# Second mixer of a two-block model: its gate blocks and both branch projections as sums of seven block products

### Which function is being tuned?

```python
def second_block(x, ...):
    h = rms_norm(x, norm1_g[l])
    z = h @ w_in[l]                              # 1024 -> 4608 columns
    u_pool, u_lru, u_gate = z[..., :o1], z[..., o1:o2], z[..., o2:o3]
    g_a = jax.nn.sigmoid(z[..., o3:o4])          # 1024 columns
    g_b = jax.nn.sigmoid(z[..., o4:])            # 1024 columns
    y_a = pooling_mixer(u_pool, pool_w[l], pool_scale[l]) @ proj_a[l]     # 512 -> 1024
    y_b = rglru_mixer(u_lru, u_gate, conv_w[l], conv_b[l], rg_w_r[l], rg_b_r[l],
                      rg_w_i[l], rg_b_i[l], rg_lambda[l]) @ proj_b[l]     # 1024 -> 1024
    x = x + (g_a * y_a + g_b * y_b) @ w_out[l]
    h2 = rms_norm(x, norm2_g[l])
    x = x + hier_moe_2(h2, ...)
```

### What was edited?

Each of four gate chunks (1024 x 512 weights by 512 tokens), both halves of the 512 x 1024 projection of branch a and both of the 1024 x 1024 projection of branch b are split in 2 x 2 blocks (256 of the output features, half of the input features, 256 tokens). Eight block products become seven, of sums and differences of blocks (s1, s2, s4 and w21 of weights; t1 to t4 of tokens). Each block product is 2 x 4 (branch a: 2 x 2) matmuls of 128 weight columns over 256 tokens. GpSimd makes the weight sums of both stages and the token sums of the gates, DVE the token sums of the projections; DVE adds the seven products up (seven additions of 512 elements on each partition for each chunk) and ACT copies one. The token sum t3 overwrites part of the input, so it is made when product 19 has been read. All four pooling products move to the second and third gate block.

```diff
-POOL_AFTER = [26, 28, 30, 32]
+GATE0 = IN20 + 5
...
+        def part(bank, left, right):
+            for p in range(2):
+                for k in range(4):
+                    last = pe.matmul(pz[:, bank, half_t[p]], left(p)[:, k, :], right[:, k, :], start=(k == 0), stop=(k == 3))
+            return last
+        def gate_block(q):
+            s1, s2, s4 = (at.__getitem__ for at in s_at[q])
+            w11, w12, w21, w22 = (lambda p, a=a, b=b: block_of(q, a, b, p) for a in range(2) for b in range(2))
+            m.stream.wait(pe, GATE0 + q)
+            if q:
+                added_up(pe, q - 1, "c12")
+            else:
+                copied_out(pe, 16)
+            part(0, w11, b_of[0, 0]).then_inc(mm, 1)
+            if q:
+                added_up(pe, q - 1, "u3")
+            else:
+                copied_out(pe, 17)
+            part(1, w12, b_of[1, 0]).then_inc(mm, 1)
+            if q:
+                added_up(pe, q - 1, "c22")
+            else:
+                copied_out(pe, 18)
+            weights_added(pe, q, "s1", 1)
+            tokens_added(pe, 1)
+            part(2, s1, t_of[1]).then_inc(mm, 1)
+            if q:
+                added_up(pe, q - 1, "c21")
+            else:
+                copied_out(pe, 19)
+            weights_added(pe, q, "s2", 1)
+            tokens_added(pe, 2)
+            part(3, s2, t_of[2]).then_inc(mm, 1)
+            if q in (1, 2):
+                pooled(2 * q - 1)
+            moved_out(pe, q, "p1")
+            weights_added(pe, q, "s4", 1)
+            part(0, s4, b_of[1, 1]).then_inc(mm, 1)
+            added_up(pe, q, "c11")
+            weights_added(pe, q, "s3", 1)
+            tokens_added(pe, 4)
+            part(1, w21, t_of[3]).then_inc(mm, 1)
+            added_up(pe, q, "u2")
+            m.stream.free(part(3, w22, t_of[4]), GATE0 + q)
...
-        for n in range(N):
+        for n in range(20):
             if n % 4 == 0:
                 m.stream.wait(pe, IN20 + n // 4)
             if n >= 4:
@@ -2863,14 +2976,10 @@
                 last.then_inc(mm, 1)
             if n % 2 and 3 <= n < 19:
                 gates_of((n - 3) // 2)
-            if n in POOL_AFTER:
-                g = POOL_AFTER.index(n)
-                pe.wait_ge(pin, g + 1)
-                if g == 0:
-                    pe.wait_ge(aa, 16)
-                if g >= 2:
-                    pe.wait_ge(pev, g - 1)
-                pe.matmul(ps[:, g % 2, :], s.pool_w[:, g, :], s.pool[:, g, :], start=True, stop=True).then_inc(pmm, 1)
+        for q in range(4):
+            if q in (1, 2):
+                pooled(2 * q - 2)
+            gate_block(q)
         keep_clock(1, ps[:, 2, :])
...
-        for n in range(20, N):
-            product_of(act, n)
-            act.activation(s.merge_gate[n - 20], pz[:, n % 4, :], ACT.Sigmoid).then_inc(ev_a, 1)
-            if n in POOL_AFTER:
-                g = POOL_AFTER.index(n)
-                act.wait_ge(pmm, g + 1)
-                act.activation(s.pool_y[:, g, :], ps[:, g % 2, :], ACT.Copy, scale=at(m.par, "pool_scale")[:, g:g + 1])\
-                   .then_inc(pev, 1)
+        def pooled(g):
+            act.wait_ge(pmm, g + 1)
+            act.activation(s.pool_y[:, g, :], ps[:, g % 2, :], ACT.Copy, scale=at(m.par, "pool_scale")[:, g:g + 1])\
+               .then_inc(pev, 1)
+        for q in range(4):
+            if q in (1, 2):
+                pooled(2 * q - 2)
+            top, low = rows_at[2 * q], rows_at[2 * q + 1]
+            multiplied(act, q, "p1")
+            act.activation(top[:, :, half_t[1]], both_p(0), ACT.Copy).then_inc(ev_a, 1)
+            if q in (1, 2):
+                pooled(2 * q - 1)
+            added_up(act, q, "c12")
+            act.activation(top, top, ACT.Sigmoid).then_inc(ev_a, 1)
+            added_up(act, q, "c21")
+            act.activation(low, low, ACT.Sigmoid).then_inc(ev_a, 1)
...
+        def gate_sums(q):
+            w21 = lambda p: block_of(q, 1, 0, p)
+            s1, s2, s4 = s_at[q]
+            m.stream.wait(pool, GATE0 + q)
+            for p in range(2):
+                pool.tensor_tensor(s1[p], w21(p), block_of(q, 1, 1, p), ALU.add).then_inc(sums_r, 1)
+            for p in range(2):
+                weights_added(pool, q, "s1", p)
+                pool.tensor_tensor(s2[p], s1[p], block_of(q, 0, 0, p), ALU.subtract).then_inc(sums_r, 1)
+            for p in range(2):
+                weights_added(pool, q, "s2", p)
+                pool.tensor_tensor(s4[p], block_of(q, 0, 1, p), s2[p], ALU.subtract).then_inc(sums_r, 1)
+            for p in range(2):
+                pool.tensor_tensor(w21(p), block_of(q, 0, 0, p), w21(p), ALU.subtract).then_inc(sums_r, 1)
+        pool.wait_ge(ev, 8)
+        pool.tensor_tensor(t_of[1], b_of[0, 1], b_of[0, 0], ALU.subtract).then_inc(token_sums_r, 1)
+        tokens_added(pool, 1)
+        pool.tensor_tensor(t_of[2], b_of[1, 1], t_of[1], ALU.subtract).then_inc(token_sums_r, 1)
+        tokens_added(pool, 2)
+        pool.tensor_tensor(t_of[4], b_of[1, 0], t_of[2], ALU.subtract).then_inc(token_sums_r, 1)
+        pool.wait_ge(fin, NT)
+        gate_sums(0)
         for g in range(4):
+            if g == 2:
+                tokens_added(pool, 3)
+                m.stream.wait_used(pool, GATE0 - 1)
+                pool.tensor_tensor(t_of[3], b_of[1, 1], b_of[0, 1], ALU.subtract).then_inc(token_sums_r, 1)
+                pool.wait_ge(xdone, 8)
+                gate_sums(1)
             copied_out(pool, 16 + g)
...
+        m.stream.wait_used(pool, GATE0)
+        gate_sums(2)
+        pool.wait_ge(pmm, 2)
+        gate_sums(3)
...
+        for q in range(4):
+            (c11, c12), (c21, c22) = ([rows[:, :, h] for h in half_t] for rows in rows_at[2 * q:2 * q + 2])
+            moved_out(dve, q, "p1")
+            multiplied(dve, q, "p2")
+            tt(c11, c12, both_p(1), ALU.add).then_inc(ev_v, 1)
+            multiplied(dve, q, "p6")
+            tt(c21, c12, both_p(3), ALU.add).then_inc(ev_v, 1)
+            multiplied(dve, q, "p5")
+            added_up(dve, q, "u2")
+            tt(c12, c21, both_p(2), ALU.add).then_inc(ev_v, 1)
+            multiplied(dve, q, "p3")
+            added_up(dve, q, "u4")
+            tt(c12, c12, both_p(0), ALU.add).then_inc(ev_v, 1)
+            multiplied(dve, q, "p7")
+            tt(c21, c21, both_p(1), ALU.add).then_inc(ev_v, 1)
+            added_up(dve, q, "u3")
+            tt(c22, c21, both_p(2), ALU.add).then_inc(ev_v, 1)
+            multiplied(dve, q, "p4")
+            added_up(dve, q, "c22")
+            tt(c21, c21, both_p(3), ALU.add).then_inc(ev_v, 1)
...
+    def plain(self, pe, w, u):
+        b = self.right[w]
+        if u == 0 or w == "b":
+            self.m.stream.wait(pe, self.chunk(w, u))
+        if u:
+            self.added_up(pe, w, 0, "c12")
+        self.part(pe, w, u, 0, self.block(w, u, 0, 0), b[0, 0]).then_inc(self.mm, 1)
+        if u:
+            self.added_up(pe, w, 0, "u3")
+        self.part(pe, w, u, 1, self.block(w, u, 0, 1), b[1, 0]).then_inc(self.mm, 1)
+    def summed(self, pe, w, u):
+        b, t, (s1, s2, s4) = self.right[w], self.right_sums[w], self.left_sums[w]
+        if u:
+            self.added_up(pe, w, 0, "c22")
+        self.weights_added(pe, w, u, 1)
+        self.tokens_added(pe, w, 1)
+        self.part(pe, w, u, 2, s1, t[1]).then_inc(self.mm, 1)
+        if u:
+            self.added_up(pe, w, 0, "c21")
+        self.weights_added(pe, w, u, 2)
+        self.tokens_added(pe, w, 2)
+        self.part(pe, w, u, 3, s2, t[2]).then_inc(self.mm, 1)
+        self.moved_out(pe, w, u)
+        self.weights_added(pe, w, u, 3)
+        self.part(pe, w, u, 0, s4, b[1, 1]).then_inc(self.mm, 1)
+        self.added_up(pe, w, u, "c11")
+        self.weights_added(pe, w, u, 4)
+        self.tokens_added(pe, w, 4)
+        self.part(pe, w, u, 1, self.block(w, u, 1, 0), t[3]).then_inc(self.mm, 1)
+        self.added_up(pe, w, u, "u2")
+        last = self.part(pe, w, u, 3, self.block(w, u, 1, 1), t[4])
+        if (w, u) == ("a", 0):
+            last.then_inc(self.mm, 1)
+        else:
+            self.m.stream.free(last, self.chunk(w, u))
     def tensor(self, pe):
-        m, s, ps = self.m, self.s, self.ps
-        m.stream.wait(pe, PRA0)
-        wa = m.ring[:, PRA0 % RING, :].rearrange("p (k n) -> p k n", k=4)
-        for n in range(8):
-            c, j = PRB0 + n // 4, n % 4
-            if j == 0:
-                m.stream.wait(pe, c)
-            if n >= 2:
-                pe.wait_ge(self.used, 2 * (n - 1))
-            wb = m.ring[:, c % RING, :].rearrange("p (k n) -> p k n", k=KD)
-            b = 4 + 2 * (n % 2)
-            for k in range(4):
-                last = pe.matmul(ps[:, b, :], wa[:, k, n * P:(n + 1) * P], s.pool_y[:, k, :], start=(k == 0), stop=(k == 3))
-            if n == 7:
-                m.stream.free(last, PRA0)
-            for k in range(KD):
```

(240 more changed lines are left out.)

### What does the profiler show before the change?

How to read it: one execution, slowest core, us unless ns; L and a number is a source line. 1 busy time by engine, 2 the same in 40 slices (tenths; PEclk the granted TensorE clock), 3 DMA queues, 4 the chain that set the end, 5 groups by cost and what they waited for, 6 DMA issues and landing times. The chain is left out here.

```text
span 1400.8 us, 19408 instructions
## 1 busy us (share of the span) xinstructions
PE 1322.7 (94%) x7876; PEld 627.2 (45%) x7876; DVE 575.9 (41%) x1236; ACT 332.1 (24%) x574; POOL 117.5 (8%) x276
## 2 busy tenths in 40 slices
PE   4999999999998996798999999999999999999997
PEld 2555536864455332233564444444444543433332
DVE  7849545535664331121758971000223542111006
ACT  5522432433111110010445651110001111111113
POOL 4100000001000110010300024000000000110000
PEclk9999999999999998899999999999999999999999
DMA  9811111064737899999641112212027388999994
GB/s 372 345 61 61 61 60 62 4 244 184 316 138 283 344 422 426 422 425 419 284 180 60 60 60 68 112 60 75 0 91 328 113 312 333 421 391 419 394 420 191
DMA packets 40938, 316.00 MB, mean 226 GB/s; under 512 B 6910, under 2 KB 6918, under 8 KB 20880
## 3 DMA queue, kind: packets, MB, share of 16 engines
q1 hardware_dynamic: 32808, 296.34, 52.7%
q0 software_dynamic: 7584, 17.33, 3.2%
q10 hardware_dynamic: 456, 1.08, 0.2%
HBM read 302.11 MB, written 22.56 MB: 232 GB/s over the span
## 5 line engine op out<-in xcount | busy, mean ns | idle before, releaser
L2821 PE MATMUL mix_ps<-y_t,store 128*128 128x512 f32 (+1 forms) x640 | 249.7, 550 | 1.4 <-ACT y_t L2902 1.4
L2821 PEld LDWEIGHTS mix_ps<-y_t,store 128*128 128x128 f32 x640 | 121.7, 190 | 126.9 <-issue 123.8
L2207 PE MATMUL m_ps<-store,par 128*32 128x512 f32 (+2 forms) x896 | 148.6, 594 | 0.0
L2207 PE MATMUL mix_ps<-store,par 128*32 128x512 f32 (+2 forms) x688 | 120.2, 619 | 24.0 <-DMA store<-in_gu 13.9
L1124 PE MATMUL mix_ps<-y_t,store 128*128 128x512 f32 x320 | 142.7, 599 | 0.0
L1124 PEld LDWEIGHTS mix_ps<-y_t,store 128*128 128x128 f32 x320 | 59.3, 190 | 71.5 <-issue 70.5
L2207 PEld LDWEIGHTS m_ps<-store,par 128*32 128x32 f32 (+2 forms) x896 | 46.1, 119 | 81.1 <-issue 81.1
L3139 DVE TENSOR_TENSOR store<-store,m_ps 128x512 f32<-128x512 f32 x8 | 5.5, 689 | 183.5 <-PE m_ps L3123 183.5
L2349 DVE TENSOR_TENSOR m2r_a<-m2r_a,m_ps 128x256 f32<-128x256 f32 x22 | 9.3, 421 | 170.8 <-ACT m2r_a L2270 170.8
L2207 PEld LDWEIGHTS mix_ps<-store,par 128*32 128x32 f32 (+2 forms) x688 | 36.3, 122 | 91.2 <-issue 91.2
L2229 PE MATMUL m_ps<-store,m2r_a 128*32 128x512 f32 (+2 forms) x448 | 76.3, 595 | 0.6 <-ACT m2r_a L2274 0.6
(11 more groups left out here) (735 smaller groups left out, 1839.3 us busy)
## 6 DMA issues: line engine op xcount, KB each, us to landing
store<-in_gu SPq DMA_DIRECT2D x54, 2048.0 KB, 15.5
store<-in_dn SPq DMA_DIRECT2D x54, 1024.0 KB, 17.2
store<-in_w_in SPq DMA_DIRECT2D x14, 2048.0 KB, 10.7
store<-in_w_ada SPq DMA_DIRECT2D x12, 2048.0 KB, 9.6
mods<-in_gu SPq DMA_DIRECT2D x10, 2048.0 KB, 13.4
mods<-in_dn SPq DMA_DIRECT2D x10, 1024.0 KB
store<-in_w_out SPq DMA_DIRECT2D x4, 2048.0 KB, 8.5
store<-y_rows SPq DMA_DIRECT2D x8, 1024.0 KB, 9.9
```

Source lines behind the costliest of these rows:

```text
L2207: last = pe.matmul(ps[who, 2 + j % 2, :], xt[:, k, who], w[:, k, :], start=(k == 0), stop=(k == KD - 1))
L2821: last = pe.matmul(pz[:, n % 4, cols], w[:, k, j * P:(j + 1) * P], m.a_t[:, k, cols], start=(k == 0), stop=(k == KD - 1))
```

### What were the times without the change?

| | |
|---|---|
| median of three runs | 1405.25 us (1403.08 to 1405.41) |
| profiled execution | 1402.55 us, span 1400.8 us |
| PE busy | 1322.7 us (94%) |
| PE weight load busy | 627.2 us (45%), overlaps PE |
| DVE / ACT / POOL busy | 575.9 (41%) / 332.1 (24%) / 117.5 (8%) us |
| DMA | 316.00 MB, mean 226 GB/s |
| gate products, 20 to 35 | about 857 to 959 us from the start of the span |
| `Merge` on PE | 961.5 to 1044.0 us |

### Faster or slower?

The kernel now needs 1.2% less time.

The changed kernel takes 1387.39 us, median of four runs (1380.76 to 1389.11), against 1404.16 us for the kernel before in the same comparison: ratio 0.9881, 95% interval 0.9850 to 0.9912, so 1.2% faster. The forecast was 1384.3 us (1380.5 to 1391.0). A stage is measured on TensorE here, from its first matmul to the first one of what follows.

A forecast was written before the change was run, and what follows sets the result against it. The prediction took TensorE to bound both gates and projections: 1405.25 us less 22.3 (12.8 gates, 9.5 projections) plus 1.3 for small waits at the seams gave 1384.3 us, range 1380.5 to 1391.0, faster at 0.94.

The forecast's parts named there:

- The price of a narrow pass: On TensorE, a half-width pass takes 0.217 us, half of a full one (0.429); 448 gate passes take 97.2 us, saving 12.8.
- The added work beside the gates: In the gates, GpSimd's sums (10.1 us a block) and DVE's additions (4.8 us) lie beside 24.3 us of TensorE.
- the term for the projections: In the projection stage (Merge), TensorE's 82.4 us of products become 336 half-width passes, 72.9 us: 9.5 us saved.
- The sum of passes: In the projections, 336 half-width passes on TensorE take 72.9 us.
- GpSimd's first weight sums: At the projections' start, these sums (5.0 us for eight) hide behind four block products of plain weights, 10.4 us.
- The rival: GpSimd and DVE shut each other out; TensorE waits 17.7 us in the recurrence, about 7 in projections: 1407.7 us; slower 0.03.
- The seam: At the seams between stages, small waits on TensorE cost 1.3 us of the saving.

### Why was the prediction nearly right, and where it lost 7 us?

**The main cause of the gain is fewer TensorE passes in the gates: 13.2 of the 14.1 us between the two profiled executions.** The gates took 113.3 us of TensorE time before and 100.1 us after, 256 passes over 512 tokens having become 448 over 256. With the new gate blocks alone, and the projections as before, the gates took 100.1 us again, and the kernel 1389.8 us against 1403.0 us (9.0 to 19.1 us less by the interval). The whole change took 1387.4 us against 1404.2 us.

**The price of a narrow pass was right.** The prediction took 0.217 us from a run of half-width passes in the trace before; the gates ran at 0.216 us a pass, although each brings a weight load of 0.19 us. 12.8 us were forecast for the gates, 13.2 us came.

**The added work beside the gates cost nothing, as forecast.** In a stretch of 35 us in the middle of the gates TensorE was busy all the time, at full clock, with 7.95 us of DVE and 10.31 us of GpSimd beside it, and it waited for no other engine in the whole stage.

**The step that failed is the term for the projections: 9.5 us forecast, 2.2 us measured** (82.5 us before, 80.3 us after, 72.9 us forecast). The sum of passes was right, and GpSimd's first weight sums did hide behind the first four block products, 10.4 us of TensorE, as it said. What failed is that it took the work of DVE and GpSimd as lying side by side at no cost. It set GpSimd's sums at 1.26 us for 512 elements and DVE's additions at 0.68 us, each from rows of an engine working alone, and DVE's eight token sums, with which the stage begins, got no term in its sum at all. At what they take alone they are 7.6 us and would have fitted into the 10.4. But both engines begin with the stage, and both read two operands from SBUF. DVE's eight token sums then took 20.0 us, about 1.67 us each for 512 elements and 3.3 for 1,024. DVE's first addition of products stands behind them in program order, TensorE needed the PSUM bank that it frees, and waited 4.88 us. In the wait the granted clock fell from its 2.4 GHz level (1.00) to the one of 1.2 GHz (0.50), so the next 16 passes took 6.1 us in place of 3.5. 4.9 + 2.6 = 7.5 us, which is what is missing, to 0.2 us.

The trace before held a sign of it. One of DVE's operations on two SBUF tensors took 0.97 us beside a sum on GpSimd, and the seven others like it 0.69 us on average (DVE and GpSimd of the kernel before):

```profile
840.13 0.97 DVE L3030 SCALAR_TENSOR_TENSOR mods<-mods 128x512 f32<-128x512 f32 x1
```
```profile
839.28 1.26 POOL L2987 TENSOR_TENSOR store<-mods,store 128x512 f32<-128x512 f32 x1
```

Each link was tested alone. With GpSimd's sums cut to 16 elements, and everything else running, the token sums took 7.4 us and TensorE's wait was gone. With GpSimd merely made to begin after DVE's token sums, with all work done, they took 7.2 us and the stage 74.3 us. With the wait filled with useless matmuls the 16 passes took 3.6 us and the stage 77.75 us: 2.5 us of the loss are the clock and 4.9 the wait. By the medians the kernel with GpSimd behind DVE took 1378.8 us and the one with the filled wait 1383.1 us, but their intervals against the kernel before (0.9810 to 0.9886 and 0.9829 to 0.9890) overlap that of the changed kernel (0.9850 to 0.9912), so only the stage lengths in the trace tell them apart.

**The rival named the right mechanism, mostly in the wrong place.** It said that GpSimd and DVE shut each other out, and put 17.7 us of it into the recurrence, where DVE is busy 33.74 of 35 us, and 7 us into the projections. In the recurrence DVE was indeed slower: two groups of its sums with two SBUF operands took 0.95 and 0.81 us on average in place of 0.68 and 0.69, and its busy time between 760 and 855 us rose from 73.96 to 81.03 us. But TensorE kept its pace of 15.45 us for two products and the small gate matmuls between them. The traces suggest two reasons, and neither was tested. About a third of DVE's time there goes to twelve reciprocals of 3.35 us, which took no longer beside GpSimd. And GpSimd's sums came in short stretches, the first weight sums between 762 and 775 us: one round of DVE's work took 20.05 us, the next ones again 15.4, and TensorE did not wait although they ran 4.6 us late. In the projections the 7 us came about almost exactly (7.3 us), but that is luck: the prediction did not work its 7 us out, it only set 30 us of GpSimd and 43 us of DVE against the 73 us of the stage. The loss arose in the first 20 us, through one instruction's place in DVE's order.

**The seam was forecast at 1.3 us, and that two numbers add up to 1.3 us is chance.** 0.8 us is the longer gap ahead of the projections, 0.5 us a later start of the whole second mixer (692.11 us in place of 691.63), ahead of anything that the change touches.

**The whole time came within 3.1 us by luck as well.** 21.0 us less than 1405.25 us were forecast. The stages of the profiled pair gave 14.1 us, 6.9 less; the medians gave 16.8 us, and their base was 1404.2 us, 1.1 lower. 6.9 - 2.7 - 1.1 = 3.1 us.

Left open: one kernel's runs lie up to 10 us apart, and so the difference between 14.1 us (profiled pair) and 16.8 us (medians) is not explained. Part of that spread lies ahead of the second mixer, where nothing was changed: leaving out the kernel with cut sums, which gets other values, its first product starts from 688.7 to 692.1 us in the profiles, and what follows the projections takes 356.3 to 358.2 us. Why was not followed.

### What carries over to other kernels?

Seven block products in place of eight pay on a TensorE-bound stage when a pass of half the width costs half of a full one (0.216 us against 0.429 here) and the sums lie beside them: 13.2 of 113.3 us. Do not price work on DVE and GpSimd from rows in which each is alone when both will read two SBUF operands at once; put one after the other where the first user allows it. Look at the first microseconds of a stage on its own: there the sums have no earlier products to hide behind, and a single wait of 5 us on TensorE cost 2.5 us more here through the clock. With GpSimd put behind DVE's token sums the projections took 74.3 us, which saves 8.2 us there in place of 2.2.

### What did the runs show of the hardware?

- **DVE and GpSimd take turns.** While both work on two SBUF operands of 512 elements, each starts one about every 1.67 us (DVE every 0.6 to 0.7 alone, GpSimd every 1.2 to 1.35); with 1,024 elements DVE's takes 3.25 to 3.4 us (1.22 alone) and GpSimd's 3.2 to 3.3 (2.36 alone). The pair takes a little less than the sum of both alone. The Trainium skill, SBUF — State Buffer, in "SBUF: two separate sides" and "Who interferes with whom", states that DVE's second pair of SBUF ports is shared with GpSimd, that a DVE instruction with two SBUF inputs contends with a GpSimd instruction that reads SBUF, and that whichever starts first has the pair for its whole length while "the other fully blocks". The traces agree: a GpSimd sum of 0.22 us lasted 1.19 us beside DVE sums of 1.22 us.
- **One PSUM operand is enough to be spared.** DVE's additions of an SBUF and a PSUM operand took 0.69 us in every kernel, with GpSimd busy or not: with GpSimd behind DVE, those at 958 to 966 us took 0.69 us while GpSimd was in its long sums, and the next instruction pair, of SBUF operands alone, took 4.29 us for two (1.95 in the changed kernel, where GpSimd was pausing). The reciprocals kept their 3.35 us. It does not hold for every operation with one tensor operand in SBUF: four small copies (64x64) at 713.1 us took 1.53 us beside a GpSimd sum, in place of 0.84 in the kernel before, and one TENSOR_SCALAR of 512 elements 0.84 us beside a GpSimd copy, in place of 0.43.
- **The same gap does not always lower the clock.** At the seam before the projections TensorE sits idle for 2.3 to 2.5 us in the changed kernel and in all four variants of it. In the changed kernel and the one with the filled wait the clock stayed at 1.00 and 48 passes took 10.60 us; in two others they took 12.28 and 12.29 us, and in the one with the old projections eight wide passes took 5.37 in place of 3.67 us. The stretches of the kernel with GpSimd behind DVE, seam and first 6 us (third column from the right is the clock):

```profile
943.70:946.22 2.52, 0.20 (x1) 0.03 (x1) 0.07 (x1) 1.06 (x1) 0.00 (x0) 1.00 0.90 260
946.22:952.20 5.98, 5.98 (x20) 4.98 (x21) 5.91 (x7) 0.60 (x1) 0.00 (x0) 0.71 0.78 329
```

  So a seam of this length cost 0 or 1.7 us, and what decides it these runs do not show. The Trainium skill, TensorE: Matmul & The Clock Gate, Part 1, says that "the default state is throttled, and activity releases the throttle", and that the moment of release varies from run to run. The rows agree with the first: after the seam the clock was low while TensorE worked again, and it was back at 1.00 from 952.20 us on. For the second, one profile of each kernel shows nothing.
